# Attention scores from split operands, with the order of the softmax and of the recurrence's steps changed

## What was changed

In the third block each of the two float32 products of a score (plain features, rotated features) is replaced by float32r products of split parts: three for the plain features and two for the rotated ones, whose high and low parts lie on the two halves of the partitions (the rotated weights are loaded twice). The keys and queries are split by a copy on ScalarE and a subtraction on VectorE. The normalisation of a block's probabilities moves from VectorE to ScalarE, which copies the turned probabilities of block n before it takes the exponentials of block n + 1; VectorE's sum and reciprocal stand one step later. The values' and probabilities' tiles lie in the memory of x, which is stored to DRAM before the heads and loaded back behind them, and the convolution has one accumulator in place of two. The tap steps are spread differently between the convolution stage and the gates. In the recurrence the two directions' keys and logs lie in one tile, four subtractions of half the elements become two of the whole through skewed access patterns, they stand before the weighting of the level before, and the norm of a finished head is put on three engines at later steps.

```diff
-    plan.append((("c_kr",), DT, [(*w, 2688, QK_ROPE)]))
+    plan.append((("c_kr",), DT, [(*w, 2688, QK_ROPE)] * 2))
...
-        plan.append((("c_uq", h), 3, [("w_uq_3", 0, 0, h * 192, 192)]))
+        plan.append((("c_uq", h), 3, [("w_uq_3", 0, 0, h * 192, 192), ("w_uq_3", 0, 0, h * 192 + QK_NOPE, QK_ROPE)]))
...
-GLA_ORDER = ("apfapap" + "aap" * 7, "apf" + "aap" * 2 + "aaap" * 5)
+GLA_ORDER = ("apfapfap" + "aap" * 7, "apfaapfaap" + "aaap" * 5)
...
-def halves(ap, half):
-    return ap.rearrange("p (n s h) -> p n s h", s=2, h=half)
+def skewed(t, half, first, second, one=False):
+
+    whole = t[:, :, :]
+    row, inner = whole.ap[0][0], whole.ap[1][0]
+    return bass.AP(tensor=whole.tensor, offset=whole.offset + first, ap=[
+        [row, P], [inner + second - first, 2], [2 * half, T // (2 * half)], [0 if one else 1, half]])
+
+
+def sides(ap, half, first):
+
+    row = ap.ap[0][0]
+    return bass.AP(tensor=ap.tensor, offset=ap.offset + first * half, ap=[
+        [row, P], [half - 2 * first * half, 2], [2 * half, T // (2 * half)], [1, half]])
...
     def finish(h):
         squares_tensor(K, pe, ("g", h), 1, P)
+        yield
         K.give(("go", h))
...
         def exponents(lv):
             half, eb = SUB_LEVELS[lv], ex[lv % 3]
-            E = eb[:, :, :].rearrange("p a (n s h) -> p a n s h", s=2, h=half)
-            fv, bv = halves(cf_[:, :], half), halves(cb_[:, :], half)
-            shape = [P, T // (2 * half), half]
-            fr = fv[:, :, 0, half - 1:half].to_broadcast(shape)
-            br = bv[:, :, 1, 0:1].to_broadcast(shape)
+            ref = skewed(b["l"], half, half - 1, half, one=True)
             if lv >= 3:
                 ve.wait_ge(*K.filled(("gsc", h, lv - 3)))
             elif h:
                 ve.wait_ge(*K.filled(("gsc", h - 1, (6, 4, 5)[lv])))
-            tt(E[:, 0, :, 0, :], fr, halves(kf, half)[:, :, 0, :], ADD)
-            tt(E[:, 0, :, 1, :], br, halves(kb, half)[:, :, 1, :], ADD)
-            tt(E[:, 1, :, 0, :], bv[:, :, 0, :], br, SUB)
-            tt(E[:, 1, :, 1, :], fv[:, :, 1, :], fr, SUB).then_inc(*K.inc("gla_diff", (h, lv)))
+            tt(sides(eb[:, 0, :], half, 0), skewed(b["k"], half, 0, half), ref, ADD)
+            tt(sides(eb[:, 1, :], half, 1), skewed(b["l"], half, half, 0), ref, SUB).then_inc(
+                *K.inc("gla_diff", (h, lv)))
...
         for at in range(n_lv + 3):
+            if at < n_lv:
+                exponents(at)
             if 0 <= at - 1 < n_lv:
                 weighted(at - 1)
-            if at < n_lv:
-                exponents(at)
...
     def finish(h):
+        yield
         root_vector(K, ve, ("g", h))
...
         root_scalar(K, ac, ("g", h))
+        yield
         yield
...
+    B, free = K.b3, K.x[:, :, :].rearrange("p k t -> p (k t)")
+
+    def in_x(i):
+        return free[:, i * KEYS:(i + 1) * KEYS]
+
+    B["side"] = [{"kn_hi": s(f"kn_hi{i}", [P, KEYS]), "kn_lo": s(f"kn_lo{i}", [P, KEYS]),
+                  "vt": in_x(i).rearrange("p (k d) -> p k d", k=KT3)} for i in range(2)]
+    B["qn_hi"], B["qn_lo"], B["qr"] = s("qn_hi", [P, T]), s("qn_lo", [P, T]), s("qr", [P, T])
+    B["turning"] = s("turning", [P, T], F32)
+    B["prob"], B["prob_t"] = [in_x(2), in_x(3)], in_x(4).rearrange("p (k t) -> p k t", k=KT3)
+    B["st"] = s("stats", [P, 2, 8], F32)
...
-TAP_STEPS = (0, 1, 3, 3, 1, 3, 3, 3)
-TAP_STEPS_GATES = 32
+TAP_STEPS = (0, 3, 4, 4, 2, 4, 4, 4)
+TAP_STEPS_GATES = 22
...
+            pe.wait_ge(*K.at("keys_turned", 1))
+            pe.wait_ge(*K.at("queries_turned", h))
             for i, (c0, width) in enumerate(KEY_PARTS):
-                mm(two[i][:, 0:width], qn[:, q], kn[:, c0:c0 + width], start=True, stop=False)
-                mm(two[i][:, 0:width], qr[:, q], kr[:, c0:c0 + width], start=False, stop=True).then_inc(
-                    *K.fill(("cs", h, n, i)))
+                to, keys = two[i][:, 0:width], slice(c0, c0 + width)
+                mm(to, qn_hi[:, q], kn_hi[:, keys], start=True, stop=False)
+                mm(to, qn_hi[:, q], kn_lo[:, keys], start=False, stop=False)
+                mm(to, qn_lo[:, q], kn_hi[:, keys], start=False, stop=False)
+                mm(to, qr[:, q], kr_hi[:, keys], start=False, stop=False)
+                mm(to, qr[:, q], kr_lo[:, keys], start=False, stop=True).then_inc(*K.fill(("cs", h, n, i)))
...
-            a = B["acc"][t % 2]
-            if t >= 2:
-                ve.wait_ge(*K.at("convolved", t - 2))
+            a = B["acc"]
+            if t:
+                ve.wait_ge(*K.at("convolved", t - 1))
...
+        b = B["side"][h % 2]
+        yield
+        yield
+        for i, (c0, n) in enumerate(KEY_PARTS):
+            ve.wait_ge(*K.at("kn_high", (h, i)))
+            tt(b["kn_lo"][:, c0:c0 + n], K.bank(("kn", h, i))[:, 0:n], b["kn_hi"][:, c0:c0 + n].bitcast(F32),
+               SUB).then_inc(*K.empty(("kn", h, i)))
+        yield
+        yield
+        yield
+        rotary(h, B["turning"][:, :])
+        ve.wait_ge(*K.at("qn_high", h))
+        tt(B["qn_lo"][:, :], K.bank(("cqn", h)), B["qn_hi"][:, :].bitcast(F32), SUB).then_inc(*K.empty(("cqn", h)))
+        ve.wait_ge(*K.at("qr_high", h))
+        low = slice(QK_ROPE, 2 * QK_ROPE)
+        tt(B["qr"][low, :], B["turning"][low, :], B["qr"][low, :].bitcast(F32), SUB).then_inc(
+            *K.inc("queries_turned", h))
...
-            pb, stat = B["prob"][n % 2], B["st"][:, n % 2, :]
+            stat = B["st"][:, n % 2, :]
             ve.wait_ge(*K.emptied(("cs", h, n, 0)))
             ve.wait_ge(*K.emptied(("cs", h, n, 1)))
             step(tt(stat[:, 5:6], stat[:, 3:4], stat[:, 4:5], ADD))
-            step(ve.e.reciprocal(stat[:, 6:7], stat[:, 5:6]))
-            ts(pb, pb, stat[:, 6:7], None, MUL).then_inc(*K.inc("divided", (h, n)))
+            ve.e.reciprocal(stat[:, 6:7], stat[:, 5:6]).then_inc(*K.inc("reciprocal", (h, n)))
 
         scores(0)
+        divided(0)
         yield
         for n in range(NT):
-            divided(n)
             if n + 1 < NT:
                 scores(n + 1)
             yield
+            if n + 1 < NT:
+                divided(n + 1)
             yield
...
+        if not k:
+            ve.wait_ge(K.sem("x_back"), 16)
         add_to_x(K, ve, k, ("out", k), lambda k: modv[:, GATE1 + k, 0:1])
...
+        else:
+            ac.wait_ge(K.sem("x_stored"), 16)
...
+            ac.wait_ge(*K.filled(("kn", h, i)))
+            act(b["kn_hi"][:, c0:c0 + n], K.bank(("kn", h, i))[:, 0:n], ACT.Copy).then_inc(*K.inc("kn_high", (h, i)))
...
-        out(B["qr"][:, :], ("cqr", h), T, QK_ROPE)
-        yield
-        out(B["qn"][:, :], ("cqn", h))
+            ac.wait_ge(*K.at("queries_turned", h - 1))
+        out(B["turning"][:, :], ("cqr", h))
+        yield
+        ac.wait_ge(*K.filled(("cqn", h)))
+        act(B["qn_hi"][:, :], K.bank(("cqn", h)), ACT.Copy).then_inc(*K.inc("qn_high", h))
+        ac.wait_ge(*K.at("rotated", h))
+        act(B["qr"][:, :], B["turning"][:, :], ACT.Copy).then_inc(*K.inc("qr_high", h))
...
+        def divided(n):
+            pb, stat = B["prob"][n % 2], B["st"][:, n % 2, :]
+            ac.wait_ge(*K.at("reciprocal", (h, n)))
+            act(pb, pb, ACT.Copy, scale=stat[:, 6:7]).then_inc(*K.inc("divided", (h, n)))
...
         scores(0)
+        divided(0)
         yield
         for n in range(NT):
+            turned(n)
             if n + 1 < NT:
                 scores(n + 1)
-            turned(n)
+                divided(n + 1)
             yield
             yield
         if h == 0:
...
+    sp.wait_ge(*K.at("x_final", ("final2", DT - 1)))
+    sp.e.dma_start(K.saved_dram, K.x[:, :, :]).then_inc(K.sem("x_stored"), 16)
...
+    sp.e.dma_start(K.x[:, :, :], K.saved_dram).then_inc(K.sem("x_back"), 16)
...
```

More of the change, by code:

```diff
@@ L781, in final_scalar @@
     root_scalar(K, ac, tag)
-GLA_NAMES = ("q", "kf", "kb", "lf", "lb", "gs")
+GLA_NAMES = ("q", "gs")
+GLA_BOTH = ("k", "l")
 def gla_tensors(K, c):
@@ L797, in gla_tensors @@
     G["head"] = [{n: s(f"{n}{i}", [P, T]) for n in GLA_NAMES} for i in range(2)]
+    for i, head in enumerate(G["head"]):
+        for n in GLA_BOTH:
+            head[n] = s(f"{n}{i}", [P, 2, T])
+            head[n + "f"], head[n + "b"] = head[n][:, 0, :], head[n][:, 1, :]
     G["ex"] = [s(f"ex{i}", [P, 2, T]) for i in range(3)]
@@ L2849, in b3_tensors @@
     K.b3["conv"] = K.tensor("c_conv", [P, DT, T + 2 * HALO], F32, c)
+    K.saved_dram = K.nc.dram_tensor("x_saved", (P, DT, T), F32, kind="Internal").ap()
     K.gates_dram = K.nc.dram_tensor("gates", (P, 2 * DT, T), F32, kind="Internal").ap()
@@ L2859, in mla_tensors @@
     B["qa"] = Split("qa", s("qa_hi", [P, 3, T], F32R), s("qa_lo", [P, 3, T], F32R))
[L2860 to L2863, removed]
+    B["kr_hi"], B["kr_lo"] = s("kr_hi", [P, KEYS], F32R), s("kr_lo", [P, KEYS], F32R)
+    B["rope"] = s("rope", [P, 2, T])
+    B["acc"] = s("acc", [P, T])[:, :]
 def mla_early_tensors(K, c):
@@ L2874, in mla_head_tensors, with s @@
 def mla_head_tensors(K, c):
```

(63 more changed lines are left out.)

## What the kernel has to compute

```python
# first block's mixer: 8 heads of 128, gated linear recurrence in both directions
q, f_fw, f_bw, iv, g = jnp.split(u @ w_in, 5, axis=-1)
logf_fw, k_fw = gate(f_fw)
logf_bw, k_bw = gate(f_bw)
o = gla_chunked(q, k_fw, iv, logf_fw) + flip(gla_chunked(flip(q), flip(k_bw), flip(iv), flip(logf_bw)))
o = rmsnorm(o, norm_w) * jax.nn.silu(heads(g))
...
# third block's attention: 8 heads, 512 queries, 768 keys (256 of context), 128 plain and 64 rotated features
s = (jnp.einsum('bqhd,bkhd->bhqk', q_nope, k_nope)
     + jnp.einsum('bqhr,bkr->bhqk', q_rope, k_rope))
p = jax.nn.softmax(s.astype(jnp.float32) * ATTN_SCALE, axis=-1).astype(v.dtype)
return jnp.einsum('bhqk,bkhd->bqhd', p, v)
```

## Where the time went without the edit

| | us |
|---|---|
| median of 3 runs | 3896.25 (3896.02 to 3897.58) |
| profiled execution, its own time | 3896.37 |
| its span | 3895.0 |

### Its profile

One profiled execution on the slowest core, in us unless ns is written; L12 is line 12 of the kernel. 1 busy time (PEld: TensorE's weight loads), 2 busy tenths in 40 slices (PEclk: granted clock), 3 DMA queues, 4 the chain that ended last, 5 costly groups with the idle time before them and its releaser, 6 DMA issues.

```text
span 3895.0 us, 40664 instructions
## 1 busy us (share of the span) xinstructions
PE 3542.7 (91%) x16514; PEld 2843.6 (73%) x16514; DVE 2335.1 (60%) x3251; ACT 1501.5 (39%) x2128; POOL 485.8 (12%) x203
## 2 busy tenths in 40 slices
PE   6888789996999987999999989999889799899998
PEld 5777668885777776888785777887678466577886
DVE  5776765457677676775675236654459774434434
ACT  4555432225666563222345233223442233323222
POOL 0000000000121220000223430001234001240000
PEclk9999899997999998999999999999999899999999
DMA  3111122222222222333210224332223001222221
GB/s 128 46 55 47 41 76 98 98 90 72 87 98 92 92 86 78 134 127 111 82 55 22 88 85 173 136 113 74 83 72 110 26 15 42 87 93 80 98 97 65
DMA packets 57753, 326.36 MB, mean 84 GB/s; under 512 B 5808, under 2 KB 8032, under 8 KB 23008
## 3 DMA queue, kind: packets, MB, share of 16 engines
q1 hardware_dynamic: 57568, 323.77, 23.4%
HBM read 317.31 MB, written 6.43 MB: 83 GB/s over the span
## 4 chain that ended last, share of the span: by engine, by line
PE 69%; DVE 17%; ACT 10%; issue 3%; DVEq 0%; DMA 0%; POOL 0%; POOLq 0%; ACTq 0%; SPq 0%
PE banks L541 10%; PE banks L542 9%; PE banks L543 9%; PE banks L562 9%; PE banks L564 9%; PE banks L563 9%; DVE c_acc L3132 4%; ACT m_EW L302 2%; ACT w_hi L302 2%; ACT work L302 2%; DVE w_lo L520 1%; ACT L297 1%; DVE work L655 1%; PE banks L3019 1%; PE banks L3018 1%
## 5 line engine op out<-in xcount | busy, mean ns | idle before, releaser
L562 PE MATMUL banks<-u_hi,w_hi 128*128 128x512 f32 x1664 | 656.8, 395 | 41.1 <-DVE u_lo L603 27.6
L302 ACT ACTIVATE w_hi<-stage 128x2048 fp32r<-128x2048 f32 (+4 forms) x268 | 485.2, 1812 | 478.4 <-PE banks L543 392.8
L563 PE MATMUL banks<-u_lo,w_hi 128*128 128x512 f32 x1664 | 653.4, 393 | 0.0
L564 PE MATMUL banks<-u_hi,w_lo 128*128 128x512 f32 x1664 | 653.1, 393 | 0.0
L520 DVE TENSOR_TENSOR w_lo<-stage,w_hi 128x2048 fp32r<-128x2048 f32 (+1 forms) x183 | 419.3, 2292 | 207.1 <-ACT w_hi L302 206.4
L520 POOL TENSOR_TENSOR w_lo<-stage,w_hi 128x2048 fp32r<-128x2048 f32 (+1 forms) x85 | 338.8, 3987 | 1596.3 <-ACT w_hi L302 1596.3
L541 PE MATMUL banks<-u_hi,w_hi 128*128 128x512 f32 (+1 forms) x1224 | 496.6, 406 | 12.2 <-DVE u_lo L603 11.9
L542 PE MATMUL banks<-u_lo,w_hi 128*128 128x512 f32 (+1 forms) x1224 | 483.3, 395 | 0.0
L543 PE MATMUL banks<-u_hi,w_lo 128*128 128x512 f32 (+1 forms) x1224 | 482.9, 395 | 0.0
L562 PEld LDWEIGHTS banks<-u_hi,w_hi 128*128 128x128 f32 x1664 | 316.6, 190 | 115.8 <-issue 50.2
L564 PEld LDWEIGHTS banks<-u_hi,w_lo 128*128 128x128 f32 x1664 | 315.9, 190 | 66.7
(11 more groups left out here) (390 smaller groups left out, 5745.1 us busy)
## 6 DMA issues: line engine op xcount, KB each, us to landing
stage<-weights SPq DMA_DIRECT2D x244, 1024.0 KB, 4.8
m_decayed<-running_sums SPq DMA_DIRECT2D x32, 512.0 KB, 4.8
ff_mod_w<-mod_weights SPq DMA_DIRECT2D x13, 1024.0 KB, 6.9
ffn_mod_w<-mod_weights SPq DMA_DIRECT2D x11, 1024.0 KB, 6.9
gates<-work SPq DMA_DIRECT2D x8, 512.0 KB, 4.4
stage<-weights SPq DMA_DIRECT2D x4, 768.0 KB, 4.1
stage<-weights SPq DMA_DIRECT2D x10, 256.0 KB, 3.1
stage<-weights SPq DMA_DIRECT2D x8, 288.0 KB, 3.1
```

The lines of the kernel that those rows point to most:

```text
L302: return self.e.activation(out, in_, func, **more)
L562: pe.e.matmul(dst[j], hi, X.hi[:, k, :], start=k == 0, stop=False)
L563: pe.e.matmul(dst[j], hi, X.lo[:, k, :], start=False, stop=False)
L564: m = pe.e.matmul(dst[j], lo, X.hi[:, k, :], start=False, stop=k == w.kt - 1)
```

## Timing with the edit

New time over old: 0.9914, so faster.

The changed kernel takes 3862.85 us (3862.66 to 3864.52), the kernel before 3896.91 us beside it: a ratio of 0.9914 (95% interval 0.9897 to 0.9931), 34 us faster. I had forecast 3816 us and 80 us. The profiled execution has a span of 3861.5 us.

What follows compares the result with a forecast made beforehand. It took TensorE as nearly full in the heads (busy 279.9 of 310 us), and the recurrence as shared by three engines, none full. Gains of 35 + 20 + 25 = 80 us gave 3816 us, between 3785 and 3855.

Steps and rivals of the forecast that it cites:

- TensorE's work in the scores: Attention heads: split products cut a block's scores from 3.34 to 1.7 us, removing 52 us of TensorE over 32 blocks.
- The give-back in the heads: Attention heads: about a third of 52 us lost, including 13 us for the queries' high and low parts; 35 us remain.
- ScalarE has room for the division: Attention heads: VectorE loses each block's 0.6 us division, which moves to ScalarE, said to have room; no separate gain.
- The taps and the wait at the heads' start: Before the heads: 22 tap steps at the gates, eight more in the convolution stage; 20 of TensorE's 24.4 us wait regained.
- The recurrence: Recurrence: fewer subtractions save 17 us of VectorE and run earlier; with the later norm the stretch shortens by 25 us.
- Storing and restoring x: Around the heads: two 2 MB transfers beside DMA engines at most a third busy, counted as nothing.

## Afterwards

### Why the prediction was wrong

The direction was right, the size was not: 34 us in place of 80. The main cause is that the low parts of keys and queries, which VectorE has to make for the split products, hold TensorE up: its next instructions wait for them. They gave back almost all that the cheaper scores had won. Without these subtractions, with the same matmuls, the kernel took 3821.47 us where the kernel before took 3897.67 us (ratio 0.9801, against 0.9914 with them), 44 us more of gain; from the first maxima of the attention to the layer norm's first square it took 263.2 us, with them 299.6 us, before the change 304.1 us.

The same stretch, from the first maxima to the first square, in the kernels that bear on this (us; the clock is the granted TensorE clock as a share of full speed):

| kernel | length | TensorE busy | TensorE idle | clock |
|---|---|---|---|---|
| before | 304.1 | 276.3 | 27.8 | 0.95 |
| changed | 299.6 | 236.6 | 63.0 | 0.91 |
| changed, three of the five products left out | 302.9 | 227.6 | 75.3 | 0.77 |
| changed, taps between the heads cut to 8 columns | 287.1 | 233.3 | 53.8 | 0.92 |
| changed, keys' subtractions left out | 275.9 | 230.1 | 45.8 | 0.92 |
| changed, all subtractions left out | 263.2 | 221.2 | 42.0 | 0.96 |

A wait costs twice here. Of the 36.4 us that all the subtractions cost, 21.0 us are idle time of TensorE and 15.4 us are busy time: the trace records 1391 matmuls in both stretches, and they take longer at 0.91 than at 0.96.

**TensorE's work in the scores (52 us): right as work, wrong as time.** A block's scores went from 3.34 to 1.82 us, near the 1.7 us forecast; over 32 blocks that is 49 us at the full clock, and TensorE's busy time in the heads fell by 39.7 us. The Trainium skill says in "FP8 and Floating Point Precision" (TensorE Precision Notes) that true float32 takes four passes through the array; the trace is near that, with 1.03 us for a float32 product over 512 columns where a float32r one starts every 0.23 us, 4.5 times. But TensorE bound the heads only as long as it had this work. A head without taps took 35.30 us with TensorE busy 33.6 us before, and 35.00 us with it busy 28.7 us after. When three of the five products were left out as well, 33 us of matmuls, the kernel took 3865.04 us against 3901.25 us (ratio 0.9904), no more gain than with them.

**The give-back in the heads (a third of the 52 us, so that 35 us are left): the step that failed.** The heads gave 4.5 us in place of 35. I weighed the new subtractions as VectorE's busy time against the division that it loses, and priced only the queries' low part as a chain, 1.6 us a head, 13 us. I did not see that the keys' low part takes over the hand-over of two PSUM banks. ScalarE used to free them with its copy; now VectorE frees them, behind the next block's maxima and behind taps, and the transposes of the block before need them. In one head ScalarE's copy ended at 3125.03 us, the subtraction began at 3130.77 us and the transposes at 3131.51 us. With the keys' subtractions alone left out, the kernel took 3834.68 us against 3901.61 us (ratio 0.9830): 33 of the 44 us. The other 11 us go with the queries' low parts, near the 13 us forecast for them (the intervals of the two runs just overlap; the stretch of the heads differs by 12.7 us). VectorE's load by itself is the smaller part: with the taps between the heads cut to 8 columns, 53 us less of VectorE's busy time, the heads shortened by 12.5 us, where the low parts, some 19 us of busy time, cost 36.4 us. Whether an earlier place of the keys' subtraction in VectorE's order would win this back was not run.

**ScalarE has room for the division, and the order of the softmax (no term of its own): right, and worth nothing that can be told.** With the old order and VectorE's division put back, the kernel took 3862.84 us against 3901.25 us (ratio 0.9898, interval 0.9884 to 0.9913), the same within the intervals.

**The taps and the wait at the heads' start (20 us): wrong as told, half by number.** I took the 27 us in which VectorE idled in the convolution stage as room for eight more steps. They were no such room: the idle time lies at the stage's start, where VectorE waits for the first tiles. From the first tile's sigmoid on, over 86.5 us, VectorE is busy 71.65 us before and 72.74 us after and has 41 taps behind it before and 43 after, so the steps ran on into the gates' stage, where 10 fewer stand. Only the two steps less in all shorten VectorE's way to the heads. TensorE's wait of 24.4 us became one of 14.3 us for the first keys' low part and one of 3.6 us for the first queries', and the stretch up to the heads shrank by 1.8 us. With the old spread put back the kernel took 3874.48 us against 3897.67 us (ratio 0.9941), so the spread is worth 10.5 us. By the traces 5.7 us of it lie up to the heads and 9.5 us inside them, where I had forecast nothing of it and where the cause stays open; some 3 us go back elsewhere. That the number comes to half of 20 is luck.

**The recurrence (25 us): right in size.** It gave 30.4 us by the traces, and with it undone the ratio rose from 0.9914 to 0.9985, 28 us. VectorE's subtractions fell by the 17 us forecast (93.6 to 76.6 us). Its wait for the exponentials fell from 26.7 to 6.4 us; the next level's subtractions now stand there. ScalarE's wait for the exponents fell from 110.0 to 53.7 us. Not in my reasoning was the clock: up to the last of the recurrence's products, 32.9 us earlier than before, TensorE is idle 19.9 us less and busy 13.0 us less (334.4 to 321.4 us), with 1829 and 1830 matmuls recorded, at 0.94 in place of 0.90. The parts of this gain (order, fewer instructions, the later norm) were not taken apart.

**Storing and restoring x (nothing): nearly.** Behind the heads the changed kernel takes 527.7 us where it took 524.5 us. No wait for the restored x shows there: TensorE's idle time is the same (29.4 us before, 29.5 us after), and the difference is its busy time for the same 2160 recorded matmuls, 498.2 us at a granted clock of 0.97 against 495.1 us at 0.98. Why the clock was lower stays open.

### What to carry to other kernels

Work taken off the busiest engine pays only until the next wait, so ask of every buffer whose last reader changes which engine now frees it, and what stands ahead of that instruction in that engine's order. From this I would put a low part that is made from a PSUM bank right behind the high part's copy, ahead of anything that waits for a later product; no run here tried it. Idle time of an engine is room for more work only if it lies where that work can already run: look at the stretch's start and end before filling it.

### What the runs showed of the hardware that I had not expected

TensorE's granted clock fell behind waits, and took back part of what was removed. In the changed kernel's third head TensorE works at 1.00 from 3110.3 to 3114.1 us and stands idle to 3117.8 us; from 3117.9 to 3122.0 us the clock is 0.50. From 3124.0 to 3127.8 us it is 1.00 again, TensorE stands idle to 3131.5 us, and from there to 3140.0 us it is 0.50. With three of five products left out, the share of full speed in the heads fell from 0.91 to 0.77, and 33 us fewer matmuls at full pace became 9.0 us less busy time (236.6 to 227.6 us). The share is a mean of the two levels, 1.2 and 2.4 GHz: in the changed kernel's third head, 45.0 us long at 0.77, TensorE was busy 35.4 us, in one without taps at 0.95 28.7 us, for the same 180 instructions.

One tap before the heads took 4.98 us in place of 0.75. In the kernel before, the timeline at the gates shows it beside GpSimd's subtraction:

```profile
2974.82 4.67 POOL L520 TENSOR_TENSOR w_lo<-stage,w_hi 128x2048 fp32r<-128x2048 f32 x1 [5.85 <-ACT w_hi L302]
2975.07 4.98 DVE L3132 SCALAR_TENSOR_TENSOR c_conv<-c_conv,vec,c_acc 128x512 f32<-128x512 f32 x1
```

The tap ends only after the subtraction has. The Trainium skill calls the port pair that VectorE shares with GpSimd an exclusive lock, held for the whole instruction, in "SBUF — State Buffer" (SBUF: two separate sides), where a VectorE instruction with two SBUF inputs, as this tap, meets a GpSimd instruction that reads SBUF, as this subtraction; the rows agree.
